# Branch products of a two-block transformer in three rounded passes, with the heads' results split into high and low parts

## The edit

The heads' results are no longer kept as one fp32 buffer (`mix`) but as a rounded high part, written by ScalarE, and a low part, written by VectorE in the new stage `head_low`; both lie where the queries and keys of that head were. The branch weights become eight groups of 128 columns, each split like other weights (before: four chunks of 256 columns, not split). Each product of a branch is three rounded passes. The first part of a group makes branches 1 and 2, the second branch 0. `branch_out` follows one tile behind the products.

```diff
@@ weights_plan @@
         for c in range(4):
-            chunk(("branch", layer), 0, KT, r(c * 2 * P, 2 * P), [(("branch", layer, c), 0, KT, 0, 2 * P)], False)
+            pair(("branch", layer), r(c * 2 * P, 2 * P), [("branch", layer, 2 * c), ("branch", layer, 2 * c + 1)])
...
@@ second_mixer @@
-    w.beside.append(pipeline("head_scores", "head_mix", "head_turn", items, last_of))
+
+    def heads():
+        kept = []
+        for stages in pipeline("head_scores", "head_mix", "head_turn", items, last_of):
+            yield kept + stages
+            kept = [("head_low", *s[1:]) for s in stages if s[0] == "head_values"]
+        yield kept
+    w.beside.append(heads())
     for j in range(3 * KT):
         w.product(("ga", layer, j), [[("gate_logits", layer, j)]])
     w.drain()
     for c in range(4):
         w.order.append(("sigmoid", layer, c))
-    for c in range(4):
-        w.order += [("product", GI["branch", layer, c], 0)] + [("branch_out", layer, c - 1, 1)] * (c > 0)
-        w.order += [("product", GI["branch", layer, c], 1), ("branch_out", layer, c, 0)]
-    w.after.append(iter([[("branch_out", layer, 3, 1)]]))
+    for j in range(KT):
+        w.order += [("product", GI["branch", layer, j], 0), ("product", GI["branch", layer, j], 1)]
+        w.order += [("branch_out", layer, j - 1)] * (j > 0)
+    w.after.append(iter([[("branch_out", layer, KT - 1)]]))
     w.settle()
...
@@ tensor_program: branch @@
-        layer, c = grp.key[1:3]
-        w, _ = m.weights(grp)
-        q.wait_ge(*at("landed", grp.chunk))
-        q.wait_ge(*at("heads", layer, len(HEADS) - 1))
-        for b, rows in enumerate(BRANCH_ROWS):
-            bank = bank_for("branch", layer, 2 * c + part, b, small=part)
-            for n, (k, r0, r1) in enumerate(rows):
-                i = mm(bank[:, 0:T], w[r0:r1, k, part * P:(part + 1) * P], m.mix[r0:r1, k, 0:T], start=n == 0, stop=n == 2)
-            i.then_inc(*products.inc("branch_sums", layer, 2 * c + part, b))
+        layer, j = grp.key[1:3]
+        _, lo = m.weights(grp)
+        hi = m.high(grp)
+        q.wait_ge(*at("lo", grp.split))
+        for b in ((1, 2), (0,))[part]:
+            bank = bank_for("branch", layer, j, b, small=j % 2)
+            q.wait_ge(*at("head_low", layer, LAST_HEAD[b]))
+            for n, (k, r0, r1) in enumerate(BRANCH_ROWS[b]):
+                z_hi, z_lo = m.h_hi_r[r0:r1, k, T:2 * T], m.h_lo_r[r0:r1, k, T:2 * T]
+                mm(bank[:, 0:T], hi[r0:r1, k, :], z_hi, start=n == 0, stop=False)
+                mm(bank[:, 0:T], hi[r0:r1, k, :], z_lo, start=False, stop=False)
+                i = mm(bank[:, 0:T], lo[r0:r1, k, :], z_hi, start=False, stop=n == 2)
+            i.then_inc(*products.inc("branch_sums", layer, j, b))
+        if part == 1:
+            prog.events[("group", gi)] = prog.events[("branch_sums", layer, j, 0)]
...
@@ scalar_program: head_values @@
-        act(m.mix[p0:p0 + HD, tile, 0:T], m.banks.of("head_values", layer, n)[p0:p0 + HD, 0:T], ACT.Copy).then_inc(
-            *made.inc("drained", "head_values", layer, n))
-        prog.events[("heads", layer, n)] = prog.events[("drained", "head_values", layer, n)]
+        act(m.h_hi_r[p0:p0 + HD, tile, T:2 * T], m.banks.of("head_values", layer, n)[p0:p0 + HD, 0:T], ACT.Copy).then_inc(
+            *made.inc("head_high", layer, n))
...
@@ vector_program @@
+    def head_low(layer, n):
+
+        _, _, tile, p0, _ = HEADS[n]
+        rows = slice(p0, p0 + HD)
+        q.wait_ge(*at("head_high", layer, n))
+        tt(m.h_lo_r[rows, tile, T:2 * T], m.banks.of("head_values", layer, n)[rows, 0:T],
+           m.h_hi_r[rows, tile, T:2 * T].bitcast(F32), ALU.subtract).then_inc(*made.inc("drained", "head_values", layer, n))
+        prog.events[("head_low", layer, n)] = prog.events[("drained", "head_values", layer, n)]
+
-    def branch_out(layer, c, i):
-        j = 2 * c + i
+    def branch_out(layer, j):
         parts = [m.half[3 * (j % 2) + b] for b in range(3)]
         if j >= 2:
             q.wait_ge(*at("y_high", layer, j - 2))
-        for b in range(3):
+        for b in (1, 2, 0):
             q.wait_ge(*at("branch_sums", layer, j, b))
-            q.wait_ge(*at("gates", layer, c))
+            q.wait_ge(*at("gates", layer, j // 2))
             tt(parts[b], m.banks.of("branch", layer, j, b)[:, 0:T], m.gates[:, b * KT + j, :], ALU.mult).then_inc(
                 *made.inc("drained", "branch", layer, j, b))
...
```

More of the change, by code:

```diff
@@ L100, in weights_plan, with chunk @@
     chunks, groups = [], []
-    splits = [0]
-    def chunk(matrix, k0, nk, cols, parts, split=True):
+    def chunk(matrix, k0, nk, cols, parts):
         chunks.append((matrix, k0, nk, cols))
         for key, kf, n, coff, ncol in parts:
-            groups.append(Group(key, len(chunks) - 1, kf, n, len(cols), coff, ncol, k0 + kf,
-                                splits[0] if split else -1))
-            splits[0] += split
+            groups.append(Group(key, len(chunks) - 1, kf, n, len(cols), coff, ncol, k0 + kf, len(groups)))
     def pair(matrix, cols, keys):
@@ L761, in finished @@
 def finished(gi):
-    grp = GROUPS[gi]
-    if grp.key[0] == "branch":
-        return "branch_sums", grp.key[1], 2 * grp.key[2] + 1, 2
     return "group", gi
@@ L775 @@
 ROTATED = [name for name in TILE_ORDER if name[1] in "ai"]
+LAST_HEAD = [max(n for n, head in enumerate(HEADS) if head[0] == branch) for branch in "abc"]
 BRANCH_ROWS = (((0, 0, P), (1, 0, P), (2, 0, P)), ((3, 0, P), (4, 0, P), (7, 0, 64)), ((5, 0, P), (6, 0, P), (7, 64, P)))
@@ L1890, in branch_out @@
             q.wait_ge(*at("y_high", layer, j - 2))
-        for b in range(3):
+        for b in (1, 2, 0):
             q.wait_ge(*at("branch_sums", layer, j, b))
-            q.wait_ge(*at("gates", layer, c))
+            q.wait_ge(*at("gates", layer, j // 2))
             tt(parts[b], m.banks.of("branch", layer, j, b)[:, 0:T], m.gates[:, b * KT + j, :], ALU.mult).then_inc(
                 *made.inc("drained", "branch", layer, j, b))
-        for b in (1, 2):
-            own()
-            tt(parts[0], parts[0], parts[b], ALU.add).then_inc(*made.inc(*(["y", layer, j] if b == 2 else [])))
+        own()
+        tt(parts[1], parts[1], parts[2], ALU.add).then_inc(*made.inc())
+        own()
+        tt(parts[0], parts[0], parts[1], ALU.add).then_inc(*made.inc("y", layer, j))
         q.wait_ge(*at("y_high", layer, j))
@@ L1909, in vector_program @@
                   values_out=values_out, forget=forget, forget_cols=forget_cols, idx_add=idx_add, topk=topk,
-                  select=select, head_scores=head_scores, head_mix=head_mix, branch_out=branch_out)
+                  select=select, head_scores=head_scores, head_mix=head_mix, head_low=head_low, branch_out=branch_out)
     walk(order, stages)
```

## The computation

```python
def hybrid_mixer(h, cos, sin, w_in, b_in, rel_bias, w_branch, w_out):
    B, S, D = h.shape
    proj = h @ w_in + b_in
    ...
    o_a = dsa_attention(qa, ka, va, qi, ki, wi)
    ...
    o_b = chunk_band_attention(qkv_b[:, :, 0], qkv_b[:, :, 1], qkv_b[:, :, 2], rel_bias)
    ...
    o_c = forgetting_attention(qkv_c[:, :, 0], qkv_c[:, :, 1], qkv_c[:, :, 2], f_c)
    gates = jax.nn.sigmoid(gate_logits.reshape(B, S, N_BRANCH, D))
    y = (gates[:, :, 0] * (o_a @ w_branch[:WIDTH_A])
         + gates[:, :, 1] * (o_b @ w_branch[WIDTH_A:WIDTH_A + WIDTH_B])
         + gates[:, :, 2] * (o_c @ w_branch[WIDTH_A + WIDTH_B:]))
    return y @ w_out
```

## Where the time went without the edit

| | |
|---|---|
| time, median of 3 runs | 2169.98 us (2169.27 to 2174.53) |
| time of the profiled execution | 2169.13 us |
| its span in the profile | 2167.8 us |
| TensorE matmul (PE), busy | 1974.4 us, 91% |
| TensorE weight load (PEld), busy | 1729.8 us, 80% |
| VectorE (DVE), busy | 1528.6 us, 71% |
| ScalarE (ACT), busy | 906.8 us, 42% |
| GpSimd (POOL), busy | 282.8 us, 13% |
| mean granted TensorE clock | 0.952 of full speed |

### One profiled run, no edit

How to read it: one execution, slowest core, us unless ns; L and a number is a source line. 1 busy time by engine, 2 the same in 40 slices (tenths; PEclk the granted TensorE clock), 3 DMA queues, 4 the chain that set the end, 5 groups by cost and what they waited for, 6 DMA issues and landing times.

```text
span 2167.8 us, 30651 instructions
## 1 busy us (share of the span) xinstructions
PE 1974.4 (91%) x12320; PEld 1729.8 (80%) x12320; DVE 1528.6 (71%) x2744; ACT 906.8 (42%) x1516; POOL 282.8 (13%) x342
## 2 busy tenths in 40 slices
PE   6987578999999879878999999999999999999998
PEld 6765456887788668668999888879999888879998
DVE  6898769976687788978876468656556468656555
ACT  2425432432233143635454445635444445535443
POOL 2110000221122102001210110001210110001210
PEclk9999768999999989978999999999999999999999
DMA  8332114446665643355855342244545343334543
GB/s 339 112 131 81 66 61 163 157 180 225 246 239 208 230 170 137 115 184 193 282 196 194 122 146 108 100 153 168 194 181 182 122 148 115 103 141 156 194 162 131
DMA packets 70494, 354.29 MB, mean 163 GB/s; under 512 B 7504, under 2 KB 11984, under 8 KB 48080
## 3 DMA queue, kind: packets, MB, share of 16 engines
q1 hardware_dynamic: 44864, 259.51, 33.2%
q0 software_dynamic: 25488, 92.81, 12.0%
HBM read 351.24 MB, written 1.05 MB: 163 GB/s over the span
## 4 chain that ended last, share of the span: by engine, by line
PE 67%; DVE 21%; DMA 6%; ACT 2%; issue 2%; SPq 1%; POOL 0%; DVEq 0%; ACTq 0%
PE psum L848 18%; PE psum L850 16%; PE psum L849 16%; DVE sb_mod_scratch L1472 6%; DMA sb_modring<-w_modT 5%; PE psum L908 3%; PE psum L892 3%; DVE r_ring L1444 3%; DVE sb_tmp L1571 1%; PE psum L1062 1%; PE psum L1079 1%; DVE sb_tmp L1516 1%; DVE sb_cols L1670 1%; DMA sb_h_lo<-w_modT 1%; DVE r_h_lo L1506 1%
## 5 line engine op out<-in xcount | busy, mean ns | idle before, releaser
L848 PE MATMUL psum<-r_h_hi,sb_hi 128*128 128x256 f32 (+1 forms) x2512 | 790.1, 315 | 17.4 <-DVE r_ring L1444 16.7
L850 PE MATMUL psum<-r_h_hi,r_ring 128*128 128x256 f32 (+1 forms) x2512 | 770.1, 307 | 0.0
L1102 ACT ACTIVATE sb_hi<-sb_ring 128x1024 fp32r<-128x1024 f32 (+3 forms) x490 | 477.4, 977 | 668.2 <-PE psum L850 605.2
L849 PE MATMUL psum<-r_h_lo,sb_hi 128*128 128x256 f32 (+1 forms) x2384 | 726.5, 305 | 0.0
L1444 DVE TENSOR_TENSOR r_ring<-sb_ring,sb_hi 128x1024 fp32r<-128x1024 f32 (+3 forms) x490 | 550.7, 1127 | 243.5 <-ACT sb_hi L1102 243.3
L848 PEld LDWEIGHTS psum<-r_h_hi,sb_hi 128*128 128x128 f32 x2512 | 477.7, 190 | 77.4 <-DVE r_ring L1444 24.9
L850 PEld LDWEIGHTS psum<-r_h_hi,r_ring 128*128 128x128 f32 x2512 | 477.5, 190 | 24.6
L849 PEld LDWEIGHTS psum<-r_h_lo,sb_hi 128*128 128x128 f32 x2384 | 453.6, 190 | 21.3
L1472 DVE SCALAR_TENSOR_TENSOR sb_mod_scratch<-sb_modring,sb_crow 128x1024 f32<-128x1024 f32 x224 | 297.1, 1327 | 75.3 <-DMA sb_modring<-w_modT 64.7
L848 PE MATMUL psum<-r_arena,sb_hi 128*128 128x256 f32 (+1 forms) x704 | 220.8, 314 | 22.2 <-DVE r_ring L1444 22.2
L850 PE MATMUL psum<-r_arena,r_ring 128*128 128x256 f32 (+1 forms) x704 | 219.4, 312 | 0.0
(11 more groups left out here) (251 smaller groups left out, 2255.5 us busy)
## 6 DMA issues: line engine op xcount, KB each, us to landing
sb_ring<-w_stream SPq DMA_DIRECT2D x174, 1024.0 KB, 4.8
sb_modring<-w_modT POOLq DMA_DIRECT2D x176, 512.0 KB, 4.0
sb_ring<-w_stream SPq DMA_DIRECT2D x64, 704.0 KB, 4.0
sb_arena<-w_mod SPq DMA_DIRECT2D x8, 512.0 KB, 11.5
sb_ring<-w_stream SPq DMA_DIRECT2D x4, 912.0 KB, 4.5
sb_ring<-w_stream SPq DMA_DIRECT2D x6, 512.0 KB, 3.7
sb_ring<-w_stream SPq DMA_DIRECT2D x4, 768.0 KB, 4.1
sb_ring<-w_stream SPq DMA_DIRECT2D x4, 640.0 KB, 3.8
```

Source lines behind the costliest of these rows:

```text
L848: mm(m.now[:, 0:n], hi[:, k, :], z_hi, start=begin, stop=False)
L849: mm(m.now[:, 0:n], hi[:, k, :], z_lo, start=False, stop=False)
L850: i = mm(m.now[:, 0:n], lo[:, k, :], z_hi, start=False, stop=end)
L1102: act(m.high(grp), m.weights(grp)[0], ACT.Copy).then_inc(*highs.inc("hi", t))
```

## Expected

The prediction took VectorE and ScalarE, with the weight splits in program order and a late start behind the sigmoids, to bound the branch stage. Out ending 5.7 us later per layer, 11 us in two, gave 2181 us, range 2170 to 2191.

## Timing with the edit

Change in run time: +0.61%.

| | before | after |
|---|---|---|
| time, median | 2170.22 us (10 runs) | 2184.77 us (10 runs) |
| lowest to highest | 2161.69 to 2174.53 us | 2175.19 to 2208.11 us |
| time of the profiled execution | 2169.13 us | 2180.34 us |
| span in the profile | 2167.8 us | 2179.0 us |
| mean granted TensorE clock | 0.952 | 0.947 |

The ratio of after to before is 1.0061, 95% interval 1.0042 to 1.0080: slower by 0.6%, clear of the spread. Executions of the changed kernel lie further apart than those before, and the longest (2190.57 and 2208.11 us) have the lowest granted clocks (0.936 and 0.934); the ratio leaves the 2208.11 us out as a slow execution.

The account below looks back on a forecast made before the run.

Parts of the forecast that it names:

- The end passes from TensorE to VectorE and ScalarE: Branch product: TensorE, which held 37.15 us of the chain in layer 2, no longer sets the end; VectorE and ScalarE do.
- A tile takes about 4.7 us: Branch column tile: 2.48 us from first gated sum to rounded y, plus 1.06 on ScalarE and 1.23 on VectorE.
- The first sums begin at 1426.8 us: Branch stage, layer 2: sums start two high parts and one low part after the sigmoids free ScalarE at 1423.44.
- The last low part of y comes at 1460.7 us: End of layer 2's branch stage: six steps of 4.7 us, one of 2.8, then 2.9 us; before, 1455.03.
- The heads' low parts are hidden or cost a little: Heads: their sixteen low parts were to be hidden or cost a little; no size given.
- TensorE needs 25 us for its 216 products, 3.2 us a tile, and saves 12 us per layer: Branch product: 216 rounded products, one every 0.12 us, take about 25 us instead of 37 for 72 plain ones.
- The rival of the forecast, 2146 us if TensorE sets the stage: Branch stage: splits and sums overlap so well that TensorE's 25 us set it, about 2146 us; faster was given 0.13.
- The loop's share: Branch stage and out: out ends 5.7 us later per layer, 11 us in two.

## Looking back

### Why the prediction was right

**Cause.** The change made the kernel 14.6 us slower (2170.22 to 2184.77 us, ratio 1.0061) because of the place in program order that the splits of the branch weights got: behind the sigmoids on ScalarE, and inside a loop in which ScalarE and VectorE wait for each other. With the same work and the order alone changed (three of four sigmoids later, the next high part before the rounding of y, the next low part inside VectorE's wait for that rounding), the kernel took 2165.86 us, level with the kernel before (1.0003, 0.9982 to 1.0025). The larger part is the late start: with the sigmoids alone moved, the time was 2172.61 us, 12.2 us less by the medians and some 8 by the ratios. The last low part of y then came 39.8 us behind the last gate copy; it was 44.4 in the changed kernel and 39.4 before. A wait of TensorE went with it, so its share is not told apart.

**The end passes from TensorE to VectorE and ScalarE: right.** The chain of waits held one block of 37.15 us of TensorE before; after, it goes round sums, additions, rounding of y, high part, low part.

**A tile takes about 4.7 us: right.** It took 4.57 us, from 1430.05 to 1434.62 us for one, made up as forecast: 2.37 us from the first sum to the rounded y (forecast 2.48), 0.98 for the high part (1.06), 1.22 for the low part (1.23). **The first sums begin at 1426.8 us: right,** at 1426.61, though behind one high part and two low parts in a row, not two high parts and one low. **The last low part of y comes at 1460.7 us: right,** at 1459.79, against 1455.03 before.

**The heads' low parts are hidden or cost a little: a little, which the sum left out.** From ScalarE's table load for the heads' exponentials to the last gate copy 110.1 us passed before, in both layers, and 111.6 and 111.8 after; in the traces of all the reordered kernels it was 111.6 to 112.0. That is 1.5 us or more per layer. In the changed kernel TensorE waits there four times for ScalarE's copies of the heads' turned scores, 0.8 us in all; before, never. No run separates the heads' low parts from the other work that moved into that stretch; VectorE's low parts of the branch weights are not it (111.6 us in layer 2 without them too).

**TensorE needs 25 us for its 216 products, 3.2 us a tile, and saves 12 us per layer: mis-sized.** A tile takes 3.95 us. The 0.12 us between products was taken from products that all have 128 rows. In the branch products two of nine row blocks have 64 rows, and at each change between 128 and 64 the next weight load starts 0.32 us after the one before it, not 0.12: four times 0.20 us in a tile. The Trainium skill says, on its page TensorEngine Tiling (Array Packing), section Tiling Modes, that changing the tiling mode drains TensorE. The 0.32 us fits that; that it is such a drain no row here shows. With all three reorderings TensorE made its eight tiles without waiting for another engine in 31.6 us, where the plain products took 37.3: it saves 5.7 us per layer, not 12. The forecast did not rest on it, since the loop of 4.57 us lies above either. But it is the main reason why, with VectorE's low part of the branch weights taken out altogether, the time was 2168.40 us and not the 2157 expected: 0.75 us on each of eight tiles make 6 us per layer. The rival of the forecast, 2146 us if TensorE sets the stage, was out of reach for the same reason.

**Not in the sum: TensorE's waits and its clock.** With the loop in front TensorE has to wait, 2.23 us for the third tile's low part and about 2 us twice for the last low parts of y. After the first wait and at the two others the granted clock is 0.50, 1.2 GHz, for some 7 us each in layer 2. The Trainium skill tells of idle gaps that bring the halved clock back (TensorE: Matmul & The Clock Gate, section HAM oscillation). The trace agrees for these waits, but in the kernel without low parts of the branch weights a wait of 2.19 us at the head of out left the clock at 1.00. At the head of out the half clock costs: from the last low part of y to out's last residual 22.3 us instead of 20.7. So out ended 6.3 us later in layer 2 where 5.7 was forecast. Measured to the root of the norm behind out, the stages of the two layers are 13.8 us longer together (68.30 and 69.02 us against 61.74 twice). The two profiled spans differ by less, 11.2 us: other stretches vary by some us from one execution to the next.

**The number is in part luck.** The loop's share was forecast too large (y late by 5.7 us, 4.8 measured in layer 2), and the clock and the stretch ahead of the gates were left at nothing. These errors lie on opposite sides, so 2181 us was forecast and 2184.77 measured.

**Why all three reorderings together are level and not below.** Of the 5.7 us per layer that TensorE saves there, 3.4 go again because the last low part of y is ready 5.7 us behind the end of the branch products (1441.78 to 1447.44), and it was 2.3 before. Another 1.5 go between that low part and the norm's root (24.35 us against 22.83), where the clock falls to half behind a wait of 2.20 us. What is left, 0.8 us, is less than the 1.5 us by which the stretch ahead of the gates is longer.

**The two causes do not add up one by one.** Against the changed kernel's 2184.77 us, the loop reorderings alone gained 1.9 us, the sigmoids alone 12.2, all together 18.9. The order that only shortens the loop (high part before the rounding of y) made the stages 8.3 us shorter in one trace and 5.3 in another, yet the medians were 2185.22 and 2184.54 us, no gain; with the low part inside the wait as well it was 2182.91 us. In these kernels the 2.23 us wait stays. Behind it TensorE, at half clock and then at 3.95 us per tile, takes over as the limit, which explains why the stage shortens by less than the loop does. It doesn't explain why the median gains nothing. The mean granted clock of single executions was 0.934 to 0.950 in the four kernels or repeats with that wait, and 0.946 to 0.956 in the kernel before and those without it. That the low clock lasts longer in many of their executions fits, but the profiled executions were among the shorter ones, so this stays open.

### What to carry to other kernels

When a product is made cheaper on TensorE by passes that need split operands, add up the loop over the other engines in program order, with every wait of one queue behind another's work, before counting TensorE's gain. Look first at what stands ahead of the first split: here moving three of four sigmoids behind it, 4.5 us of ScalarE, gave back 8 to 12 of 14.6 us. Count a product's rate from products of the same shapes in the same order; grouping row blocks of equal size would avoid changes of row count, which was not tried here. To see whether added work is hidden, measure between two marks of one engine around it: times from the start of the span differ between traces for other reasons.

### What the runs showed of the hardware

- A change of row count between neighbouring products holds the next weight load: 0.32 us from load to load instead of 0.12, for 128 to 64 and for 64 to 128 alike.
- A wait of 2.23 us on TensorE, with dense products before and after it, was followed by 7 us at half clock in layer 2 (0.50 from 1427 to 1433 us). Such a wait does not always lower it: the kernel without low parts of the branch weights waited 0.97 us in the branch product and 2.19 us at the head of out, and the clock stayed at 1.00.
- At a granted clock of 1.00 the same feed-forward products of layer 2 took 181.84 us in one execution and 177.78 in another of a kernel that doesn't differ there: 0.120 against 0.117 us a product, on 1511 products in 181 and in 177 us. What sets it the traces don't show.
